# A decoder step with gathered experts: mixer gates, expert choices and score maxima set in other slots

**Trace summary.** One profiled execution on the slowest core, in us unless ns is written; L12 is line 12 of the kernel. 1 busy time (PEld: TensorE's weight loads), 2 busy tenths in 40 slices (PEclk: granted clock), 3 DMA queues, 4 the chain that ended last, 5 costly groups with the idle time before them and its releaser, 6 DMA issues.

```text
span 3353.6 us, 63007 instructions
## 1 busy us (share of the span) xinstructions
PE 2484.1 (74%) x25205; PEld 940.0 (28%) x25205; DVE 2304.5 (69%) x5496; ACT 1354.5 (40%) x4161; POOL 1247.4 (37%) x1131
## 2 busy tenths in 40 slices
PE   5888987867766676668888897877777667666665
PEld 3666222403201220112236462223223013201000
DVE  8824776677777787465554458766877777778655
ACT  4542333334334343334433235563443343334333
POOL 0000434434444444333411227663444444444442
PEclk7989998869967986779999998988889679877677
DMA  9768999999999999999956369999999999999997
GB/s 357 303 267 325 414 409 416 422 426 421 425 424 420 424 422 417 407 408 421 422 190 242 120 235 393 400 412 421 425 425 423 424 425 423 423 424 394 426 426 316
DMA packets 178951, 1284.33 MB, mean 383 GB/s; under 512 B 22281, under 2 KB 23409, under 8 KB 30713
## 3 DMA queue, kind: packets, MB, share of 16 engines
q0 software_dynamic: 151632, 1109.72, 79.8%
q1 hardware_dynamic: 26128, 168.87, 13.1%
q10 hardware_dynamic: 896, 1.71, 0.1%
HBM read 1268.04 MB, written 12.18 MB: 382 GB/s over the span
## 4 chain that ended last, share of the span: by engine, by line
DMA 42%; PE 29%; DVE 15%; ACT 8%; issue 4%; POOL 1%; SPq 0%; DVEq 0%; ACTq 0%; POOLq 0%; PEldq 0%
DMA arena<-peer_uv,arena 39%; PE psum L3059 10%; DVE arena L2411 8%; PE psum L2984 3%; PE psum L2943 3%; DMA arena<-b_mod 2%; PE psum L2797 2%; PE psum L3466 2%; ACT arena L1716 1%; ACT arena L1713 1%; POOL arena L1348 1%; DVE arena L2323 1%; PE psum L3148 1%; ACT arena L1703 1%; PE psum L3429 1%
## 5 line engine op out<-in xcount | busy, mean ns | idle before, releaser
L3059 PE MATMUL psum<-arena 32*32 32x512 f32 x16384 | 1383.9, 746 | 727.3 <-ACT arena L1716 668.3
L1348 POOL DMA_INDIRECT arena<-peer_uv,arena x1040 | 1145.1, 1101 | 1687.0 <-PE psum L3059 1457.4
L2411 DVE SCALAR_TENSOR_TENSOR arena<-arena 128x1024 f32<-128x1024 f32 x1040 | 1271.1, 1226 | 657.8 <-DMA arena<-peer_uv,arena 643.3
L1703 ACT ACTIVATE arena<-arena 128x1 f32<-128x1 f32 x944 | 190.9, 202 | 1355.4 <-DVE arena L2411 1354.6
L3059 PEld LDWEIGHTS psum<-arena 32*32 32x32 f32 x16384 | 209.9, 114 | 1643.6 <-ACT arena L1716 1448.5
L1716 ACT ACTIVATE arena<-arena 128x32 f32<-128x32 f32 x928 | 298.3, 321 | 30.3
L2984 PEld LDWEIGHTS psum<-arena 128*128 128x128 f32 x2048 | 259.0, 201 | 156.4 <-issue 151.4
L2984 PE MATMUL psum<-arena 128*128 128x128 f32 x2048 | 295.3, 295 | 1.1 <-ACT arena L1640 1.1
L1713 ACT ACTIVATE arena<-arena 128x1 f32<-128x1 f32 x944 | 277.8, 294 | 30.7
L2943 PE MATMUL psum<-arena 128*128 128x512 f32 x256 | 127.9, 633 | 3.0 <-DVE arena L2241 2.2
L2797 PE MATMUL psum<-arena 128*9 128x128 f32 x2048 | 83.3, 329 | 61.5 <-DMA arena<-b_mod 46.5
(11 more groups left out here) (353 smaller groups left out, 2404.0 us busy)
## 6 DMA issues: line engine op xcount, KB each, us to landing
arena<-w_mod SPq DMA_DIRECT2D x64, 1024.0 KB
arena<-peer_wq SPq DMA_DIRECT2D x16, 2048.0 KB, 12.3
arena<-peer_uv,arena POOLq DMA_INDIRECT x1040, 10.5
arena<-w_glu SPq DMA_DIRECT2D x5, 2048.0 KB, 13.0
arena<-mod_rows SPq DMA_DIRECT2D x5, 1024.0 KB
arena<-w_o SPq DMA_DIRECT2D x1, 4096.0 KB
arena<-x_after_layer SPq DMA_DIRECT2D x7, 512.0 KB
arena<-w_uq SPq DMA_DIRECT2D x1, 3072.0 KB, 12.5
```

What stands on the lines that cost most here:

```text
L1348: pool.indirect_dma_start(ring[r], None, a[f"peer_uv{t // 5}"], bass.IndirectOffsetOnAxis(ap=ix, axis=0)).then_inc(landed[r], 16)
L1703: act.activation(col, col, ACT.Gelu_apprx_tanh).then_inc(s_gl, 1)
L2411: dve.scalar_tensor_tensor(out=u, in0=u, scalar=GELU_IN if beside_exps(t, m) else 1.0, in1=h, op0=ALU.mult, op1=ALU.mult, accum_out=at(DOT ...
L3059: ins = pe.matmul(acc_of(t, i, c), diag[rows, r, :], ring[r][rows, D + 512 * c:D + 512 * (c + 1)], start=(m == 0), stop=last, skip_group_c ...
```

**Timings so far.**

| what | value |
|---|---|
| time, median of 3 runs | 3345.51 us |
| profiled execution, its own time | 3355.68 us |
| its span in the trace | 3353.6 us |
| PE busy | 2484.1 us (74%) |
| VectorE busy | 2304.5 us (69%) |
| ScalarE busy | 1354.5 us (40%) |
| GpSimd busy | 1247.4 us (37%) |
| DMA moved, mean rate over the span | 1284.33 MB, 383 GB/s |
| chain that ended last | DMA 42%, PE 29%, VectorE 15%, ScalarE 8% |

**Reference program.**

```python
# layer 0: state-space mixer, then a gated product
z = gelu(y); a, g = split(z @ w_glu, 2); out = a * sigmoid(g)
x = x + ga1 * out
# layer 1: latent attention, in blocks of 128 queries
s = (ql @ ckv.T + qp @ kr.T) * SM_SCALE ; p = softmax(mask(s)) ; o = p @ ckv
# both layers: PEER
q = (xb @ w_q).reshape(T, 8, 2, 128)
s = einsum("thsd,hsnd->thsn", q, sub_keys)
top_s, top_i = top_k(s, 16)                      # for both halves of a head
best_s, idx = top_k(all 256 sums of the halves, 16)
g = softmax(best_s)
act = gelu(einsum("td,thkd->thk", xb, u_emb[idx]))
x = x + ga2 * einsum("thk,thkd->td", g * act, v_emb[idx])
```

**Patch.** In block 0 the parts of heads 1 to 7 stand in other slots (head 1 at 1.25 slots a part, the others from slot 8 at 2 slots a part, from slot 7 at 2.2 before). The gate of a unit of the gated product stands two slots behind the unit's last product (one before), and the addition four (two before). In block 5 the maximum and the exponentials of the second head of a pair, and its scaling, stand one slot later.

```diff
-                            m = 1 + m if m < 6 else 7 + int(2.2 * (m - 6))
+                            m = 1 + int(1.25 * m) if m < 6 else 8 + 2 * (m - 6)
                             extra[m].append(("top", t0, h, part))
...
                         for piece in range(4):
                             m = 1 + (4 * (4 * (u - 4) + piece)) // 3
                             extra[m].append(("glu", u, piece))
-                        extra[m + 1].append(("gate", u))
-                        extra[m + 2].append(("gsum", u))
+                        extra[m + 2].append(("gate", u))
+                        extra[m + 4].append(("gsum", u))
...
-                    extra[s + 3] += [("pmax", n), ("pmax", n + 1)]
-                    extra[s + 4].append(("pscale", n))
-                    extra[s + 5] += [("pscale", n + 1), ("pturn", n)]
+                    extra[s + 3].append(("pmax", n))
+                    extra[s + 4] += [("pmax", n + 1), ("pscale", n)]
+                    extra[s + 5].append(("pturn", n))
+                    extra[s + 6].append(("pscale", n + 1))
                     extra[s + 7] += [("pturned", n), ("pturn", n + 1)]
```

**After the run.** The edit cost 0.52% of the run time.

The changed kernel takes 3363.69 us (median of 5 runs, 3360.26 to 3366.12) against 3345.51 us before (5 runs, 3338.48 to 3346.61). The ratio is 1.0052 with a 95% interval of 1.0039 to 1.0066: about 17 us slower by the ratio (18 us by the medians), outside the forecast range and on the other side.

What follows compares the result with a forecast made beforehand. The prediction took the stream of expert gathers (426 GB/s, DMA share 1.01) to bound the kernel where the change acts. Gains of 2.5 us in the mixer part and 2.5 us in attention took 5 us off 3345.5: 3340.5 us, range 3332 to 3348.

Steps and rivals of the forecast that it cites:

- the wider distance between GpSimd's two scalings: Block 5 attention: GpSimd's two scalings stand two slots apart instead of one, counted within the 2.5 us gain there.
- the strongest way to a slower kernel: Second scaling one slot ahead of its transposition: 16 more exposed PE waits, 12 us, ending at 3352.5 us; slower's chance 0.11.
- The 13.9 us in 18 waits: PE's waits before the change, taken as waits for the first scaling, 0.77 us each; used to price 16 more.
- The gain expected in block 0: Mixer part: most waits for gate products and gates go, returning about 2.5 us of the 3.3 us the stream lost.
- two slow windows of 20 us: Mixer part of block 0: gathers at 388 and 394 GB/s against 426, read as losses of 1.8 and 1.5 us.
- The gain expected from parting the maxima: Attention part: the two maxima no longer stand together ahead of one dot; with the parted scalings, 2.5 us gained.
- A third of 7.7 us of shortfall: Attention part: windows at 329 and 360 GB/s lose 4.6 and 3.1 us; a third, 2.5 us, taken as gain.
- the choices finished sooner: Block 0: finishing the choices six slots sooner changes no gather, since heads are needed 16 slots apart.

**Why the prediction was wrong.**

The forecast was 3340.5 us, 5 us faster than before; the kernel became about 17 us slower.

**The main cause.** The change puts GpSimd's scaling of the second head of a pair one gather later, and PE's transposition of that head, which needs it, stays where it was. That one step, put alone into the kernel before, made it 3359.2 us against 3343.7 (ratio 1.0046, 1.0032 to 1.0060); with that step alone taken out of the changed kernel, it took 3344.2 us (1.0000, 0.9988 to 1.0011). Both agree with the 1.0052 of the whole change within the intervals.

**How a step of about 1.9 us on an engine busy 37% of the time costs 17 us.** PE and GpSimd each work in the order of the plan and wait for each other: PE's product frees a buffer, GpSimd issues the gather into it and then scales, PE transposes the scaled head and only then comes to its next products. Between the product that lets GpSimd go on and the transposition of the second head, PE now has one more expert product to do and nothing else. In a case of the changed trace at 2139 to 2144 us this product took 1.04 us (1.96 us for one at 2144.89 us), while GpSimd needed 1.78 us for a gather's issue and 1.58 us for the scaling of 512 columns, and PE stood idle for 3.47 us. In query block 3 (slots 53 to 101 of block 5) PE's waits for the scaling rose from 1.8 to 25.3 us, 22.5 us of them at the eight second heads, which had made it wait for nothing before. The chain of work that ended last shows what bound that stage: transfers of gathered rows were 27.3% of it before and 8.5% after, GpSimd's scaling 6.7% and 13.8%. With the one step moved alone transfers were 8.6%, with it taken out of the changed kernel 29.0%. VectorE waited longer for the transposed heads too (27.1 us, 6.3 before), but PE's waits for ScalarE's weights fell from 26.4 to 6.9 us, so PE was not held up by way of VectorE and ScalarE. The stage took 157 us instead of 144, the busy share of the DMA engines fell from 0.99 to 0.94, and 12.7 of the 16 us that the changed trace lost after its first dot stand there. With the scaling cut to 128 columns the same order took 141 us in that stage, as did the old order.

**The step that failed: the later scaling was left out of the sum.** The forecast took the wider distance between GpSimd's two scalings as part of a gain of 2.5 us and put the wait behind the second one at nothing; that step alone cost 15.5 us (3359.2 against 3343.7 us). The prediction did see this wait and named it as the strongest way to a slower kernel, at 12 us and a chance of 0.11, but read its price from a row that does not say it. The 13.9 us in 18 waits, 0.77 us each, were taken for PE's waits for first heads; they are waits of weight loads, 9 of them (6.4 us) for first heads and 9 (7.5 us) for second ones, and the matmuls themselves waited 1.8 us in 3. In the changed trace the weight loads of the 16 second heads waited 51.1 us in 15 waits, 3.4 us each, and the matmuls 37.4 us, 2.5 us each. That 12 us came near 15.5 us is in part luck: a wait was priced over four times too low and every wait counted as exposed, while those of query block 2 cost nothing in the changed trace.

An equal distance in slots was not an equal amount of work. The first head's transposition also stands one slot behind its scaling, but besides the product PE has the next pair's scores to do in between (2.08 us at 2146.78 us of the changed trace) and, but for the first pair of a query block, the product of the pair before with the values (1.98 us at 2150.78 us). For the second head there is the one product.

**The gain expected in block 0 (2.5 us) did not show.** The waits went as forecast, ScalarE's for the gate products from 17.0 to 1.7 us, VectorE's for the gates from 9.2 us to none. But VectorE's waits for gathered rows rose from 46.2 to 52.2 us, and 2.3 us won by the middle of the block were 0.4 us at its end. Over seven traces block 0 took 352.4 to 353.2 us without this part of the change and 351.4 to 353.4 us with it. With this part alone the kernel took 3345.2 us (0.9996, 0.9983 to 1.0009), an interval that does not exclude 2.5 us. The loss of the stream read off two slow windows of 20 us was no measure of what the gates cost: in both the DMA engines were busy (shares of 0.99 and 1.00) and moved fewer bytes, and in the changed trace such a window (388 GB/s) lies a little earlier, without those waits.

**The gain expected from parting the maxima (2.5 us) did not show either.** With everything changed but GpSimd's second scaling, query block 3 took its old 144 us, and the kernel's interval (0.9988 to 1.0011) excludes the 5 us of both gains together. A third of 7.7 us of shortfall had been put down to the maxima with no wait in the trace to say so.

**What nothing here contradicts:** that the choices finished sooner change nothing. The block 0 part, which they belong to, gives 0.9996; they were not moved alone.

**Open.** Query block 2 has the same order. In two of the three traces with the scaling at its full width and later place there, the waits cost nothing: PE waited 16.4 us for the scaling with the whole change and 20.1 us with that step moved alone, and slots 7 to 53 took 127.9 and 126.1 us against 127.6 before. In the third, with the scaling cut in query block 3 alone, PE waited 19.0 us and these slots took 137 us, against 126 us in the old order. What decides it from run to run wasn't tried. In query block 3 the mean granted clock was 0.85 against 0.91 before, and PE was busy 124.7 us for the same matmuls instead of 115.8, which is 9.0 of the 13 us; the other 4 us are more idle time. How much of the loss is the clock's, and how much the wait's, was not separated.

**What to carry to other kernels.**

When a producer is moved later in a plan of in-order engines, count the work that its consumer still has between the release and the use, in microseconds at the clock of that stage, and set it against the producer's whole path, with the instruction that stands ahead of it in its queue (here a gather's issue). A slot is no unit of slack: one slot was enough for the first head and not for the second. And when the waits that a change removes are followed by a wait for transfers, the change is worth only what it returns to the transfers, to be counted at the end of the stage and not in its slow windows.

**What was not expected of the hardware.**

The scaling of 512 columns on GpSimd took 1.58 us at 2142.22 us, but 2.63 us at 2132.26 us of the changed trace, where VectorE took dots (both inputs in SBUF) beside it:

```profile
2132.26 2.63 POOL L1369 TENSOR_SCALAR arena<-arena 128x512 f32<-128x512 f32 x1
2132.30 1.24 DVE L2412 SCALAR_TENSOR_TENSOR arena<-arena 128x1024 f32<-128x1024 f32 x1
...
2133.54 1.54 DVE L2412 SCALAR_TENSOR_TENSOR arena<-arena 128x1024 f32<-128x1024 f32 x1
```

The scaling was 1.05 us longer, and the second dot 0.3 us longer than the first. The Trainium skill, "SBUF — State Buffer", section "Who interferes with whom", says that a VectorE instruction with two SBUF inputs contends with a GpSimd instruction that reads SBUF, and that issue order decides who is blocked. These rows agree with the contention; the scaling and the first dot start 0.04 us apart. Elsewhere in the trace the order shows: a scaling that began while a dot was running took 1.85 us (at 2170.17 us, beside a usual dot of 1.23 us from 2169.36 us), and one that began 0.15 us ahead of a dot took 1.58 us, and the dot 1.63 us (at 2230.25 us). No run here isolates it.
